# Weight transfers of two units each: 1 MB with 8 KB rows, in a ring of eight pairs, in a hybrid decoder step on eight cores

### What does this kernel compute?

```
h = rmsnorm(x)                       # D_MODEL = 2048
z = h @ w_in                         # 11,288 columns: GLA q, k, v, gate, low rank; FoX q, k, v, f; two gates
o_gla = gated linear attention       # 4 heads, dk 128, dv 256, state carried
o_fox = forgetting attention         # 8 heads, dh 128, for samples over 256 cached positions too
merged = sigmoid(gate_a) * (norm(o_gla) * silu(gr) @ w_pa) + sigmoid(gate_b) * (o_fox @ w_pb)
x = x + merged @ w_o
h = rmsnorm(x)
y = rmsnorm(x + (silu(h @ w_gate) * (h @ w_up)) @ w_down)    # D_FF = 5632
```

### What does the change do?

Units 2k and 2k + 1 of `PLAN` come in one DMA. The host lays the two units of a pair out side by side, so that each of 128 rows is 8 KB long in DRAM and goes to 8 KB that lie together in SBUF. SyncE issues 244 DMAs of 1 MB in place of 488 of 512 KB, and ahead of each, from unit 16 on, waits for the second unit of the pair that had the two slots. There is one landing semaphore for each of eight pairs. TensorE still takes unit by unit and waits for the semaphore of the unit's pair. SBUF holds what it held.

So that the units of each pair are neighbours in one tensor, `PLAN` changes at 14 of its 488 places: key units of heads 0 and 1 come head by head, and between the FoX keys there are now 8 or 6 block units where there were 7.

```
+PAIRS = RAW // 2
...
 def plan():
...
-    units = [("key", n, i) for i in range(2) for n in range(2)]
+    units = [("key", n, i) for n in range(2) for i in range(2)]
...
-    for n, after in zip(range(5, KEYS), (7, 7, 7, 7, 7, 8, 0)):
+    for n, after in zip(range(5, KEYS), (8, 6, 8, 6, 8, 8, 0)):
         key(n)
         blocks(after)
...
         if kind == "down":
-            return w_down[8 * n + i]
+            return w_down[(8 * n + i) // 2]
...
-        landed = [ctx.enter_context(nc.semaphore(f"weights_landed_{s}")) for s in range(RAW)]
+        landed = [ctx.enter_context(nc.semaphore(f"weights_landed_{s}")) for s in range(PAIRS)]
...
                 if u >= RAW:
-                    sp.wait_ge(on["units_done"], u - RAW + 1)
-                sp.dma_start(raw[:, u % RAW, :], source(u)).then_inc(landed[u % RAW], 16)
+                    sp.wait_ge(on["units_done"], u - RAW + 2)
+                sp.dma_start(raw[:, u % RAW:u % RAW + 2, :].rearrange("p a b -> p (a b)"), source(u)).then_inc(landed[u % RAW // 2], 16)
...
-            for u in range(UNITS):
+            for u in range(0, UNITS, 2):
                 load(u)
...
-                pe.wait_ge(landed[u % RAW], 16 * (u // RAW + 1))
+                pe.wait_ge(landed[u % RAW // 2], 16 * (u // RAW + 1))
...
+def _paired(name, w):
+
+    if not name.startswith("w_") or name == "w_narrow" or w.shape[2] != WIDTH:
+        return w
+    return w.reshape(-1, 2, P, WIDTH).transpose(0, 2, 1, 3).reshape(-1, P, 2 * WIDTH)
```

More of the change, by code:

```diff
@@ L225, in source @@
         if kind == "down":
-            return w_down[8 * n + i]
+            return w_down[(8 * n + i) // 2]
         if kind == "key":
-            return w_key[2 * n + i] if n < GH else w_fox[2 * (n - GH) + i]
+            return w_key[(2 * n + i) // 2] if n < GH else w_fox[(2 * (n - GH) + i) // 2]
         if kind == "gv":
-            return w_gla[8 * n + i]
+            return w_gla[(8 * n + i) // 2]
         if kind == "fv":
-            return w_fox[2 * FH + 8 * n + i]
+            return w_fox[(2 * FH + 8 * n + i) // 2]
         if n < J_FQ:
-            return w_gq[i]
+            return w_gq[(i) // 2]
         if n < J_R:
-            return w_fox[2 * FH + 16 + 8 * (n - J_FQ) + i]
+            return w_fox[(2 * FH + 16 + 8 * (n - J_FQ) + i) // 2]
         if n < J_GATE_A:
-            return w_gla[16 + 8 * (n - J_R) + i]
+            return w_gla[(16 + 8 * (n - J_R) + i) // 2]
         if n < J_PA:
-            return w_gates[8 * (n - J_GATE_A) + i]
+            return w_gates[(8 * (n - J_GATE_A) + i) // 2]
         if n < J_PB:
-            return w_pa[4 * (n - J_PA) + i]
+            return w_pa[(4 * (n - J_PA) + i) // 2]
         if n < J_OUT:
-            return w_pb[4 * (n - J_PB) + i]
+            return w_pb[(4 * (n - J_PB) + i) // 2]
         if n < J_FFN:
-            return w_out[8 * (n - J_OUT) + i]
-        return w_gate_up[8 * (n - J_FFN) + i]
+            return w_out[(8 * (n - J_OUT) + i) // 2]
+        return w_gate_up[(8 * (n - J_FFN) + i) // 2]
     with ExitStack() as ctx:
@@ L1374, in _lay_out @@
     }
-    shared = {n: np.ascontiguousarray(v) for n, v in shared.items()}
+    shared = {n: np.ascontiguousarray(_paired(n, v)) for n, v in shared.items()}
     turns = []
@@ L1401, in _lay_out @@
         })
-        turns[-1] = {n: np.ascontiguousarray(v) for n, v in turns[-1].items()}
+        turns[-1] = {n: np.ascontiguousarray(_paired(n, v)) for n, v in turns[-1].items()}
     maps, positions = [], []
```

### Where does the old version spend its time?

How to read it: one execution, slowest core, us unless ns; L and a number is a source line. 1 busy time by engine, 2 the same in 40 slices (tenths; PEclk the granted TensorE clock), 3 DMA queues, 4 the chain that set the end, 5 groups by cost and what they waited for, 6 DMA issues and landing times.

```text
span 819.0 us, 11031 instructions; the slowest of 8 cores (816.9 to 819.0 us)
## 1 busy us (share of the span) xinstructions
PE 667.4 (81%) x4969; PEld 338.1 (41%) x4969; DVE 84.8 (10%) x187; ACT 60.4 (7%) x145; POOL 15.2 (2%) x29
## 2 busy tenths in 40 slices
PE   4999999999999999988878766666666666676665
PEld 3756765576676655532323222222222222222221
DVE  4213121121302200100000000000000000000002
ACT  4131010000100101000100000000000000000001
POOL 2200000000000000000000000000000000000000
PEclk9999999999999998888878999999999999999999
DMA  8999999999999999999999999999999999999994
GB/s 263 330 338 325 337 320 316 302 324 331 338 324 341 324 332 329 333 331 327 336 321 346 317 343 330 335 344 316 345 319 339 322 336 328 338 340 323 336 324 152
DMA packets 73021, 265.14 MB, mean 324 GB/s; under 512 B 8462, under 2 KB 8462, under 8 KB 72847
## 3 DMA queue, kind: packets, MB, share of 16 engines
q1 hardware_dynamic: 71109, 258.52, 95.6%
q0 software_dynamic: 1344, 4.01, 1.4%
q10 hardware_dynamic: 522, 1.91, 0.7%
HBM read 263.06 MB, written 1.34 MB: 323 GB/s over the span
## 4 chain that ended last, share of the span: by engine, by line
DMA 59%; PE 37%; SPq 3%; issue 0%; ACT 0%; DVE 0%; DVEq 0%
PE banks L955 36%; DMA weights_raw<-in_w_gate_up 26%; DMA weights_raw<-in_w_down 25%; DMA weights_raw<-in_w_out 5%; DMA weights_raw<-in_w_fox 3%; SPq L400 3%; PE banks L958 1%; SPq L403 0%; ACT y L644 0%; ACT y L636 0%; SPq L404 0%; DVE resid L907 0%; ACT rms L491 0%; ACT rms L490 0%; DVE rms L915 0%
## 5 line engine op out<-in xcount | busy, mean ns | idle before, releaser
L955 PE MATMUL banks<-weights_raw,area 128*40 128x256 f32 x2368 | 329.1, 404 | 131.9 <-DMA weights_raw<-in_w_gate_up 84.8
L955 PEld LDWEIGHTS banks<-weights_raw,area 128*40 128x40 f32 x2368 | 125.5, 120 | 329.9 <-DMA weights_raw<-in_w_gate_up 168.8
L955 PE MATMUL banks<-weights_raw,x_in 128*40 128x256 f32 (+2 forms) x1024 | 132.5, 432 | 1.2 <-DMA weights_raw<-in_w_fox 1.2
L955 PE MATMUL banks<-x_in,weights_raw 128*128 128x264 f32 x384 | 92.8, 401 | 10.5 <-DMA weights_raw<-in_w_key 10.5
L955 PEld LDWEIGHTS banks<-x_in,weights_raw 128*128 128x128 f32 x384 | 74.4, 197 | 27.6 <-DMA weights_raw<-in_w_key 11.2
L955 PEld LDWEIGHTS banks<-weights_raw,x_in 128*40 128x40 f32 (+2 forms) x1024 | 55.2, 116 | 45.1 <-issue 10.2
L857 DVE SCALAR_TENSOR_TENSOR y<-banks,rms,y 104x256 f32<-104x256 f32 x11 | 5.3, 483 | 385.7 <-PE banks L955 385.7
L955 PE MATMUL banks<-weights_raw,y 128*32 128x128 f32 (+2 forms) x416 | 30.7, 329 | 0.0
L955 PEld LDWEIGHTS banks<-weights_raw,y 128*32 128x32 f32 (+1 forms) x416 | 16.6, 117 | 21.4 <-issue 17.4
L613 ACT ACTIVATE y<-banks,rms 104x256 f32<-104x256 f32 x11 | 5.2, 474 | 213.0 <-PE banks L955 213.0
L955 PE MATMUL banks<-weights_raw,fox_in 128*40 128x256 f32 x128 | 17.6, 438 | 0.0
(11 more groups left out here) (220 smaller groups left out, 216.9 us busy)
## 6 DMA issues: line engine op xcount, KB each, us to landing
weights_raw<-in_w_gate_up SPq DMA_DIRECT2D x176, 512.0 KB, 19.1
weights_raw<-in_w_down SPq DMA_DIRECT2D x88, 512.0 KB, 19.1
weights_raw<-in_w_gates SPq DMA_DIRECT2D x64, 512.0 KB, 13.4
weights_raw<-in_w_fox SPq DMA_DIRECT2D x48, 512.0 KB, 14.9
weights_raw<-in_w_gla SPq DMA_DIRECT2D x32, 512.0 KB, 14.4
weights_raw<-in_w_out SPq DMA_DIRECT2D x32, 512.0 KB, 18.7
weights_raw<-in_w_pa SPq DMA_DIRECT2D x16, 512.0 KB, 11.9
weights_raw<-in_w_pb SPq DMA_DIRECT2D x16, 512.0 KB, 10.1
```

The costliest lines, as they stand in the source:

```text
L955: return pe.matmul(out, lhsT, rhs, start=start, stop=stop, skip_group_check=True)
```

### How long did it take before?

| | us |
|---|---|
| median of 3 runs (lowest, highest) | 821.02 (819.55, 821.43) |
| the profiled execution | 821.37 |
| span of its slowest core, core 2 | 819.0 |
| spans of the eight cores | 816.9 to 819.0 |
| TensorE (matmul) busy | 667.4 (81%) |
| TensorE (weight load) busy | 338.1 (41%) |
| VectorE busy | 84.8 (10%) |
| ScalarE busy | 60.4 (7%) |
| GpSimd busy | 15.2 (2%) |
| bytes moved by the core's DMA engines | 265.14 MB |

### What was predicted before the run?

The prediction took the DMA rate of the weight stream, 329 GB/s, as the bound. 821.4 - 8.6 (rate) + 1.1 (waits) = 813.9 us, given as 815 with the bound on the waits; 8 in 10 from 797 to 832.

### Did it help?

Faster: a run takes 1.1% less time than it did.

The changed kernel takes 812.0 us (median of 4 runs, 811.49 to 813.54), against 821.02 before on the same chip (3 runs; a fourth took 872.47); the ratio is 0.9889, 95% interval 0.9873 to 0.9906. Its profiled execution took 812.32 us; the one before, 821.37. Beside three later kernels on one chip it took 811.12 against 820.02, ratio 0.9901 (0.9887 to 0.9915). Experiments e1 to e4 and e9 to e12 ran on two other chips, where in nearly every execution some or all cores, those of the kernel before too, ran at a lower clock up to 343 us and needed mostly 14 to 30 us more, so they are read by their windows after 343 us, by the cores that stayed under 835 us, and by the ratio to the kernel before on that chip.

The account below looks back on a forecast made before the run.

Parts of the forecast that it names:

- The sign: Whole kernel: faster was held likeliest, chance 0.50, against 0.20 for no difference and 0.30 for slower.
- the range: Whole kernel's time: 797 to 832 us for 8 in 10; 797 to 819 if faster.
- the main step: Weight stream: 8 KB rows in half the transfers raise the rate; wrong if it moved over 3% or not at all.
- the gain of rate: Weight transfers: 1.4% less time, 6.6 us from 343 to 811 us, 8.6 us with the earlier lead.
- the start: First unit on TensorE: weights up to 1.6 us later, covered by 2.1 us of slack, so costed at nothing.
- The shared slowdown: Dips in rate on neighbouring cores, 289 and 291 GB/s: packets slowed by something two cores share outside their own engines.
- that rival: Weight stream: memory shared by two cores sets the rate whatever the rows; no difference, 820 to 823 us, chance 0.20.
- gain kept as lead: From 200 to 343 us: faster transfers get 2.0 us further ahead, repaid when TensorE gets light units after 343.
- SyncE's later wait: Refilling a pair's first slot 1.06 to 1.6 us later: costed at nothing, with 2 us as the bound.
- The order: Moving units at 14 places: steps shift by at most 1.3 us of TensorE's time, costed at nothing.
- The end: Behind the last landing: two units of TensorE work remain in place of one, costing 1.06 us more.
- the coarse ring: Ring by pairs: too coarse if DMA share fell below 0.98 after 343 us; granularity rival 823 to 826 us, chance 0.12.

Follow-up runs that it names:

- e1: Changed kernel with 1 MB transfers but each 8 KB row cut into two of 4 KB: 859.29 us against 853.06 for the kernel before (1.007).
- e4: Changed kernel with units 0 and 1 in transfers and semaphores of their own: 844.17 us against 853.06 for the kernel before (0.9896).
- e9: Kernel before with each 4 KB row cut into two of 2 KB, 512 KB transfers kept: 871.24 us against 849.45 (1.026).
- e12: Kernel before with only the changed order of units: 848.72 us against 849.45 (0.9991).
- e10: Changed kernel with 1 MB transfers and rows of 4 KB, run once more: 852.22 us against 849.45 for the kernel before (1.003).
- e7: Changed kernel with first two and last four units alone, and four-unit transfers (16 KB rows) from unit 192: 807.0 us, 0.9849 of the kernel before.
- e11: Kernel before with the new order and waits by pair, 512 KB transfers and 4 KB rows kept: 853.44 us against 849.45 (1.0047).
- e5: Not described in the text; apparently the changed kernel rerun beside later kernels on one chip: 811.12 us against 820.02 (0.9901).

### Why was the prediction right, and where it was not?

The sign, the range and the main step held, with 812.0 us for 815. Two terms were off, in opposite directions: the gain of rate was sized too small, and the start was costed at nothing. That 812.0 lies as near as 3 us to 815 is in part their meeting.

**What bounds.** As the prediction put it, only the rate can move the time much. The rates after 343 us, in the same window of 447 us:

| rows | kernel | GB/s | us a unit | packets of an engine in a unit |
|---|---|---|---|---|
| 2 KB | e9 | 316 | 1.659 | 16 |
| 4 KB | before; e10 | 332; 331 | 1.579; 1.584 | 8 |
| 8 KB | changed | 340 | 1.542 | 4 |
| 16 KB | e7, most cores | 342 | 1.533 | 2 |

A unit is 524,288 bytes, 128 rows on 16 engines. From one line to the next a packet less saves (1.659 - 1.579) / 8 = 10 ns, (1.584 - 1.542) / 4 = 10 ns, and (1.542 - 1.533) / 2 = 5 ns (7 by core 0's 343), where a rounding of the rates by 0.5 GB/s makes 0.5 ns in the first, 1 in the second and 2 in the third. About 10 ns a packet beside its bytes explains the first three lines. The last step saves about half of that; engines that idle for up to 1% of a unit's 1.53 us there (share 0.99 on six cores) would make up the 11 ns that are missing, but the two were not taken apart. The Trainium skill, DMA: Bandwidth & Descriptors, section Why small descriptors are slow, names a fixed price of about 3 cycles a packet. The estimate of 1.1% that the prediction worked out from it is less than half of the 2.4% between 332 and 340, and the measurement decides.

**The term that was mis-sized: the rate.** I took -1.4% between -6.5% and +2.5%. It is -2.4%, and the last 296 units take 155.19 MB / 332 - 155.19 MB / 340 = 467.4 - 456.4 = 11.0 us less, where I had 6.6. I could not price a packet from the rows that I chose, and chose too near to no change.

**The shared slowdown.** It was read rightly as something between neighbouring cores, and wrongly given weight as a limit that would absorb the gain: that rival would have left e9 and the changed kernel at 329 to 331.

**Before 343 us: the step that failed, the start.** The prediction had 2.0 us of gain kept as lead from 200 to 343 us, nothing for the start and for SyncE's later wait, and 1.1 us in the sum as a share of their bound of 3.6. The lead came: from the first matmul on `w_pb` to the first on `w_out` cores 4 to 7 gained 2.6 us. At the start I took the 5.93 us of unit 0's matmuls in the earlier trace rows for waits on scaled tiles of x, with 2.1 us of slack in them. The rows say otherwise. On core 2, before the change:

```profile
L955 PE MATMUL banks<-x_in,weights_raw x16: 386/647/807, 16.3 to 21.8; 128*128 128x264 f32 x16
L654 ACT ACTIVATE x_in<-area,gains x8: 497/499/515, 5.5 to 13.8; 128x264 f32<-128x264 f32 x8
L928 DVE TENSOR_SCALAR x_in<-area,gains x8: 351/355/358, 5.5 to 13.7; 128x264 f32<-128x264 f32 x8
```

These are durations in ns (least, median, most) and the first and last start in us. The last scaled tile was begun at 13.8 us and took 0.5, so all sixteen stood there 2 us ahead of the weights, and no matmul waited for one. The sixteen records follow one another without a pause, most of them 647 ns long and the last ones 386: TensorE was slow, not waiting. On core 5 the same sixteen took 6.87 us after 6.81, though the weights came 3.65 us later, so no slack was used up. The granted clock in a window around them is 0.51 before and 0.52 after, the level of 1.2 GHz, after an engine that had idled for 10.47 and 13.94 us:

```profile
15.00:22.00 7.00, 6.17 (x14) 4.83 (x15) 3.62 (x6) 1.00 (x2) 2.00 (x2) 0.51 0.99 330
```

```profile
19.00:26.00 7.00, 6.52 (x16) 5.07 (x16) 0.00 (x0) 0.00 (x0) 1.55 (x2) 0.52 1.01 310
```

The clock column shows 1.00 for core 2 at this place, but its records have the length of core 5's, 647 ns, up to 20.4 us. So nothing covered the delay: of 3.0 us at the first matmul 2.3 were left at `w_pb`. It was also larger than costed, 3.0 us on the mean of the cores instead of 1.6, and why stays open.

For SyncE's later wait, nothing was right as far as the runs show (e11 beside e12). The engines do idle 9.3 us more on core 5 from 50 to 343 us than before, but TensorE has the same work there and up to `w_pb` doesn't wait: faster transfers only reach the ring's end sooner. This is the answer to where 21.1 us of packet time went: 11.0 us count behind 343 us, and 9.3 fall into a stage paced by TensorE behind a full ring. The mean of cores 4 to 7 gained 11.0 us. The time is that of the slowest core, which gained 8.5 in these two executions, as the cores now lie further apart; with e5, over all executions of both kernels on one chip, the median core gained 8.6 us (816.3 to 807.7). Why the cores differ more in the profiled execution is open.

**The order** cost nothing, as forecast (e12). **The end** is as forecast: two units, 1.93 us, behind the last landing. **The packets** are 37,883 where 37,885 were named, and transfers in the long stage land after 22.8 us, near the 20 and more that were named. The DMA share after 343 us stays at 1.00 where the coarse ring was feared.

### What carries over to other kernels?

Where DMA engines are full, look at the length of the rows, not of the transfers: with 512 KB to 1 MB in a transfer, twice the row was worth 2.4% of rate at 4 KB, and halving the transfer's count at equal rows nothing. Price the coarser ring separately, in the stage where the other engine sets the pace: there a faster stream only fills the ring sooner, a pair less of it cost 3.4 us, and a first piece of twice the size made TensorE start 3.0 us later. Then give the first and last pieces transfers of their own, and take longer rows where the stream alone sets the pace: e7, with both, is the fastest here at 0.9849 of the kernel before.

### What did the runs show of the hardware that I had not expected?

- A packet costs about 10 ns beside its bytes with all engines full and all eight cores streaming, from 2 KB to 8 KB alike (316, 331 or 332, and 340 GB/s); from 8 to 16 KB the rate rose only to 342.
- Cutting one transfer of 128 partitions into two of 64 took the rate from 340 to near 230 GB/s for hundreds of us, with 16 engines at 97.5%: 1097.99 us, where the kernel before took 853.06 on that chip.
- A slowdown shared by two cores (289 and 291 GB/s in one window) was no sign of a limit on the mean: the mean followed the rows' length all the same.
- TensorE's first sixteen matmuls on weights took 6.81 and 6.87 us on core 5 at a granted clock of 0.51 and 0.52, behind 10.47 and 13.94 us of idling, and the second unit's sixteen 3.83 us on core 2: what looked like a wait for data was a slow engine.
